# One decoder step on one core: keys and values of the sample group loaded in another order, the block compression as 64x64 matmuls, the norm boundaries interleaved otherwise

### Which function is being tuned?

```python
h, gate = modulated_norm(x, c, w_mod, b_mod, g_in)    # rmsnorm(x)*(1+scale)+shift
x = x + gate * rmsnorm(sublayer(h), g_out)
```

```python
blk = rows.reshape(B, nb, 32, N_KV, 64) + pe           # 18 blocks for each of 4 kv heads here
k_cb = gelu(blk.reshape(B, nb, N_KV, 32 * 64) @ w1) @ w2   # w1 is (2048, 64), w2 (64, 64)
```

### What was edited?

**Sample attention.** `kld` gets eight slots and all eight samples' keys are loaded in SP's place of the first four, during the attention loop. After the loop SP issues the values of samples 0 to 4, then the weights of `attn_out`'s first two units, then waits for the scores of all samples (`ksT` lies where the rest goes), then issues the values of samples 5 to 7, and then the other weights.

**Compression.** `w1` holds both c side by side without zeros, and is loaded at once. Each of the 32 products is now two of 64x64: partitions 0 to 63 and 64 to 127 of `RT` are multiplied apart. Even r go to the same half of `pn`, odd r to the other half of `pm[0]`; ACT copies the odd sum, and two products with the identity add it, crossed over. The zeroing of `w1b` on POOL is gone. Pieces 16 and 17 stand together behind `hidden(0)`, pieces 18 and 19 behind `hidden(1)`, and not in its middle. The second gelu and its products move behind the gates' product.

**Boundaries.** In each, the third piece's product, two tiles of the sum, its transposes, the other six tiles, and then the fourth piece. The 28 small products are cut into 10 and 18. Of the gates' pieces that followed the boundaries of layers' MLPs, one is now multiplied after the first of the unit's eight steps, one after the fourth.

```diff
-            for part, done, ld in (("k", "sk_tr", kld), ("v", "sv_done", vld)):
...
+            cached_rows(0, kld, range(NS))
+            sp.wait_ge(S["pair_done"], PAIRS)
+            sp.wait_ge(S["kvp_out"], 16 * 4)
+            cached_rows(1, vld, range(5))
+            sp.wait_ge(S["mod_done"], 22)
+            bout(0, True)
+            sp.wait_ge(S["s_sc"], 2)
+            cached_rows(1, vld, range(5, NS))
+            with sp.Fori(1, 4) as i:
+                bout(i, False)
...
-            def mod_boundary(q, m, extra=None):
+            def mod_boundary(q, m, extra=(lambda: None,) * 3):
 
                 mod_product(q, range(4))
                 norm_sum(m)
                 mod_product(q, range(4, KT))
                 mod_product(q + 1)
+                extra[0]()
                 mod_transpose(q)
                 mod_transpose(q + 1)
-                mod_pair(q + 2)
-                if extra is not None:
-                    extra()
-                norm_tiles(m + 1, range(KT))
+                mod_product(q + 2)
+                norm_tiles(m + 1, range(2))
+                mod_transpose(q + 2)
+                extra[1]()
+                norm_tiles(m + 1, range(2, KT))
+                mod_product(q + 3)
+                mod_transpose(q + 3)
+                extra[2]()
...
-                mod_product(gates)
-                mod_product(gates + 1)
+                def gate_products(k):
+                    if k in (1, 4):
+                        mod_product(gates + k // 4)
...
                 for r in range(32):
-                    if c == 1 and r == 16:
-                        mod_pair(18)
-                    last = mm(pn[:, 0:162], w1b[:, r, :], RT[:, :, r:2592:32], start=(r == 0), stop=(r == 31))
+                    for f in range(2):
+                        out = 64 * (f ^ (r % 2))
+                        last = mm((pn[out:out + 64, 0:162], pm[0][out:out + 64, 0:162])[r % 2], w1[64 * f:64 * f + 64, c, r, :],
+                                  RT[64 * f:64 * f + 64, :, r:2592:32], start=(r < 2), stop=(r == 31))
+                last.then_inc(S["hid_odd"], 1)
+                pe.wait_ge(S["odd_kept"], c + 1)
+                for f in range(2):
+                    src, out = slice(64 * f, 64 * f + 64), slice(64 - 64 * f, 128 - 64 * f)
+                    last = mm(pn[out, 0:162], ident[src, src], hodd[src, :], start=False, stop=True)
                 last.then_inc(S["hid_done"], 1)
...
             cached_pages(0)
             hidden(0)
...
+            mod_pair(16)
             cached_pages(1)
+            compressed(0)
             hidden(1)
...
+            mod_pair(18)
...
             last.then_inc(S["g_done"], 1)
+            compressed(1)
+            pe.wait_ge(S["cmp_kept"], 2)
...
-            mod_boundary(12, 3, extra=first_kept_rows)
...
+            mod_boundary(12, 3, extra=(first_kept_rows, lambda: block_bias(0, 10), lambda: block_bias(10, 28)))
...
             cmp_weights(0)
+            cmp_weights(1)
```

More of the change, by code:

```diff
@@ L211, in decoder_step @@
         a_at = put.pos[0]
-        w1b = put("w1b", 128, 32, 128)
+        w1 = put("w1", 128, 2, 32, 64)
         put = layer(a_at)
@@ L231, in decoder_step @@
         put = layer(n_at + NT * 4)
+        per_ = [put(f"per{c}", 32, 128) for c in range(2)]
+        hodd = put("hodd", 128, 162)
+        assert put.pos[0] <= n_at + 2 * NT * 4
+        put = layer(st_at)
         hx = put("hx", 128, 2, 80)
@@ L256, in decoder_step @@
         assert put.pos[0] <= n_end
-        put = layer(z_at + 16512)
-        vld = [put(f"vld{s}", 128, 4, 256) for s in range(4)]
         put = layer(h_at)
-        kld = [put(f"kld{s}", 128, 4, 256) for s in range(4)]
-        ksT = [put(f"ksT{s}", 128, 2, 512) for s in range(4)]
+        kld = [put(f"kld{s}", 128, 4, 256) for s in range(NS)]
         assert put.pos[0] <= h_at + 2 * KT * NT * 4
@@ L752, in _, with unit @@
             mod_pair(2)
-            def unit(phase, i, s, hi, lo, slot=None, waits=()):
+            def unit(phase, i, s, hi, lo, slot=None, waits=(), between=None):
                 n = UBASE[phase] + 2 * i + s
@@ L775, in unit, with phase @@
                 last.then_inc(S["unit_done"], 1)
-            def phase(name, hi, lo, waits=(), extra=None):
+            def phase(name, hi, lo, waits=(), extra=None, between=None):
                 def body(i, first):
                     for u in range(2):
-                        unit(name, i, u, hi, lo, waits=waits if first and u == 0 else ())
+                        unit(name, i, u, hi, lo, waits=waits if first and u == 0 else (),
+                             between=between if first and u == 0 else None)
                     if first and extra is not None:
@@ L1323, in _ @@
             root(1)
-            rows(6, 10)
-            squares(2, lambda k: [("x_updated", k + 2)])
+            rows(6, 8)
+            squares(2, lambda k: [("x_updated", k + 2)], between={0: 8})
             act.wait_ge(S["s_tr"], 1)
@@ L1328, in _ @@
             root(2)
+            rows(9, 10)
             act.wait_ge(S["s_taken"], 1)
@@ L1335, in _ @@
             root(3)
-            rows(12, 16)
-            squares(4, lambda k: [("x_updated", 9 + k + 2)])
+            rows(12, 14)
+            history_out(0)
+            squares(4, lambda k: [("x_updated", 9 + k + 2)], between={0: 14})
             root(4)
-            history_out(0)
+            rows(15, 16)
             sh, s_, _ = site(4)
@@ new lines, in _ @@
+            odd_half(0)
+            rows(16, 18)
+            gelu(0)
+            act.wait_ge(S["hid_done"], 1)
+            page_rows(1)
+            act.wait_ge(S["cmp_done"], 1)
+            fn(kcT[:, :, :], pnb[1][:, 0:160].rearrange("p (g n) -> p g n", g=2), ACT.Copy).then_inc(S["cmp_kept"], 1)
+            rest_of_rows(1)
+            odd_half(1)
+            act.wait_ge(S["hid_done"], 2)
+            act.wait_ge(S["gate_w_in"], 16)
+            fn(wg_hi[:, :, :], wg_raw[:, :, :], ACT.Copy).then_inc(S["wg_hi_s"], 1)
@@ L1407, in _ @@
+            rows(18, 20)
             sh, s_, _ = site(2)
@@ L1517, in _ @@
             root(5)
-            rows(22, 26)
-            squares(6, lambda k: [("x_updated", 18 + k + 2)])
+            rows(22, 24)
+            squares(6, lambda k: [("x_updated", 18 + k + 2)], between={0: 24})
             root(6)
+            rows(25, 26)
             ffn(1, 4)
@@ L1785, in _, with gelu @@
                 v.tensor_copy(dst, src).then_inc(S["tr_taken_v"], 1)
-            for c in range(2):
-                if c == 1:
-                    mods(18, 20)
+            def gelu(c):
                 dve.wait_ge(S["hid_done"], c + 1)
```

164 lines of the change are left out of this document (80 added, 84 removed).

### Where does the old version spend its time?

One profiled execution on the slowest core, in us unless ns is written; L12 is line 12 of the kernel. 1 busy time (PEld: TensorE's weight loads), 2 busy tenths in 40 slices (PEclk: granted clock), 3 DMA queues, 4 the chain that ended last, 5 costly groups with the idle time before them and its releaser, 6 DMA issues.

```text
span 1686.7 us, 32650 instructions
## 1 busy us (share of the span) xinstructions
PE 1546.0 (92%) x12345; PEld 1398.6 (83%) x12345; DVE 783.9 (46%) x1379; ACT 614.1 (36%) x1081; POOL 197.2 (12%) x209
## 2 busy tenths in 40 slices
PE   4889998999999999899879999975888999999996
PEld 3689995999999999699659655552867999999996
DVE  2524335666326662532031366654146664166724
ACT  3422333433323332343232466642335343233322
POOL 0001121011001112100003000000210110011120
PEclk9899999999999999999889999997989999999997
DMA  8453348233323335425923011514391233223321
GB/s 297 163 171 87 100 150 275 59 91 92 104 80 87 92 110 184 134 63 119 332 68 76 13 27 27 163 52 120 118 309 38 87 99 104 78 85 96 101 86 56
DMA packets 270472, 193.81 MB, mean 115 GB/s; under 512 B 32771, under 2 KB 236851, under 8 KB 270245
## 3 DMA queue, kind: packets, MB, share of 16 engines
q1 hardware_dynamic: 267761, 184.38, 36.4%
q10 hardware_dynamic: 2628, 8.33, 1.4%
HBM read 186.80 MB, written 10.45 MB: 117 GB/s over the span
## 4 chain that ended last, share of the span: by engine, by line
PE 82%; ACT 5%; DVE 4%; DMA 4%; issue 2%; SPq 2%; ACTq 0%; POOL 0%; DVEq 0%
PE pu L771 64%; PE pm L964 2%; PE pn L886 2%; PE pn L698 2%; ACT Pb L1442 2%; PE pu L977 2%; PE pu L714 1%; PE pu L726 1%; PE pu L988 1%; DMA w_raw<-in_a_w_in 1%; PE pu L954 1%; DMA mw_h<-in_mod_w 1%; DMA mw_z<-in_kv_mod_w 1%; DMA mw_z<-in_mod_w 1%; PE pn L954 1%
## 5 line engine op out<-in xcount | busy, mean ns | idle before, releaser
L771 PE MATMUL pu<-h_hi,w_hi 128*128 128x260 f32 x2240 | 457.6, 286 | 19.4 <-DVE h_lo L1638 10.1
L771 PE MATMUL pu<-h_hi,w_lo 128*128 128x260 f32 x2240 | 454.0, 285 | 0.0
L771 PE MATMUL pu<-h_lo,w_hi 128*128 128x260 f32 x2240 | 453.6, 284 | 0.0
L771 PEld LDWEIGHTS pu<-h_hi,w_hi 128*128 128x128 f32 x2240 | 348.6, 190 | 24.9 <-issue 8.3
L771 PEld LDWEIGHTS pu<-h_hi,w_lo 128*128 128x128 f32 x2240 | 348.1, 190 | 0.0
L771 PEld LDWEIGHTS pu<-h_lo,w_hi 128*128 128x128 f32 x2240 | 347.8, 190 | 0.0
L1664 DVE TENSOR_TENSOR w_lo<-w_raw,w_hi 128x1024 fp32r<-128x1024 f32 (+1 forms) x164 | 215.7, 1316 | 260.0 <-ACT w_hi L1132 212.2
L1132 ACT ACTIVATE w_hi<-w_raw 128x1024 fp32r<-128x1024 f32 (+1 forms) x158 | 176.0, 1117 | 79.2 <-PE pu L771 62.2
L771 PE MATMUL pu<-act_hi,w_hi 128*128 128x260 f32 x832 | 167.8, 283 | 0.1
L771 PE MATMUL pu<-act_hi,w_lo 128*128 128x260 f32 x832 | 167.5, 282 | 0.0
L771 PE MATMUL pu<-act_lo,w_hi 128*128 128x260 f32 x832 | 167.4, 282 | 0.0
(11 more groups left out here) (313 smaller groups left out, 1599.2 us busy)
## 6 DMA issues: line engine op xcount, KB each, us to landing
w_raw<-in_ffn_w_up SPq DMA_DIRECT2D x88, 512.0 KB, 3.8
mw_z<-in_mod_w SPq DMA_DIRECT2D x14, 2048.0 KB, 13.0
w_raw<-in_ffn_w_down SPq DMA_DIRECT2D x32, 704.0 KB, 4.6
w_raw<-in_a_w_in SPq DMA_DIRECT2D x24, 512.0 KB, 3.8
mw_w<-in_mod_w SPq DMA_DIRECT2D x6, 2048.0 KB, 12.8
mw_h<-in_mod_w SPq DMA_DIRECT2D x4, 2048.0 KB, 11.6
w_raw<-in_w_kv SPq DMA_DIRECT2D x12, 512.0 KB, 3.7
w_raw<-in_a_w_out SPq DMA_DIRECT2D x8, 512.0 KB, 3.7
```

Source lines behind the costliest of these rows:

```text
L771: last = mm(pu[slot][:, PSO + HALF * c:PSO + HALF * (c + 1)], w[:, k, :], h[:, k, HALF * c:HALF * (c + 1)], start=(k == 0 and w is w_hi[s] ...
```

### What were the times without the change?

| | |
|---|---|
| median of 3 runs | 1695.39 us (1695.04 to 1697.68) |
| profiled execution | 1688.48 us |
| its span, first to last instruction | 1686.7 us |
| mean granted clock of PE | 0.962 of 2.4 GHz |
| PE busy, in 12345 matmuls | 1546.0 us, 92% |
| DVE, ACT, POOL busy | 46%, 36%, 12% |

### What happened to the run time?

The edit saved 2.7% of the run time.

The changed kernel takes 1649.96 us (median of 3 runs, 1649.9 to 1652.34) for 1695.39: a ratio of 0.9732, 95% interval 0.9713 to 0.9751, or 45.4 us less. The forecast was 1643, with 1636 to 1650 as the likeliest case's own range: the result lies at the upper edge of it. The profiled execution took 1652.34 us, with a span of 1650.5, 36.1 us less than the profiled one of before.

What follows compares the result with a forecast made beforehand. PE, 82% of the chain of waits (DMA 4%), was taken to bound the kernel. Terms of -19.8, -22.9, -7.3, -0.3 and -2.0 sum to -52.3 us: 1688.5 to 1636.2, median 1643; likeliest range 1636 to 1650, with rivals 1633 to 1660.

Steps and rivals of the forecast that it cites:

- compression, K to norm: Compression: with shorter products and the reordered pieces, the norm behind it starts at 851.2 for 873.48, 22.3 us earlier.
- sample attention: Sample attention: waits for keys and values go, and attn_out comes at 1162.8 for 1185.76, -22.9 us.
- last boundary: Last boundary: norm 9.0 us earlier without the wait for the 2 MB piece, less 1.7 for half clock; -7.3 us.
- first boundary: First boundary: the sum ends with tile 7, norm 1.5 us earlier, less 1.2 for half clock; -0.3 us.
- second boundary: Second boundary: sum and norm some 1.1 us earlier, 18 of 28 small products behind it end sooner; -2 us.
- Quadrants: Compression: four 64x64 tiles side by side bring a hidden's products to 10.5 us, 11.6 with its tail, for 17.9.
- rival A: Compression: quadrants overlap only two wide, hidden takes 18.1 + 1.1 us, gain 6.5 for 19.8, time 1656; chance 0.18.
- Landed 19.3 us later, at 819.2, now 820.5.: Compression, second piece behind hidden(0): SP 1.3 us later, landing as long after issue as before, PE waits for it.
- So ends 17.5 us after it.: Second gelu's products, moved ahead of the queries: end 17.5 us after the norm's start for 15.0, costing 2.5 (0 to 4).
- Rival B: Boundaries give nothing: products behind the sum and between its tiles lower the clock; 9.6 us lost, time 1653; chance 0.10.
- C: Compression: quadrants run one after another, each waiting for its weights; 62 us a hidden, time 1744; chance 0.03.
- D: Sample attention: values still come late, which would need more than 7 us of delay on SP; chance 0.02.

Runs made afterwards that it cites:

- e1: The changed kernel run once more with no edit; median 1651.97 us, ratio 0.975 to the kernel before.
- e6: The kernel before with the sample attention's part of the change alone; median 1672.58 us, ratio 0.9862 to the kernel before.
- e8: The kernel before with the compression's part of the change alone; median 1685.00 us, ratio 0.9944 to the kernel before.
- E10: The changed kernel with each product reading 81 neighbouring columns of RT from each half instead of every 32nd; 1654.65 us in a single run.
- E9: The changed kernel with products of odd and even r in the same two quadrants, at most two side by side; 1665.25 us in a single run.
- E11: The changed kernel with the two row tiles writing to two PSUM banks instead of sharing one; 1652.62 us in a single run.
- E2: The changed kernel with ACT's four output DMAs issued later, behind the exponential of the gates; median 1643.64 us, ratio 0.971 to the kernel before.
- E3: The changed kernel with the weights of both hiddens issued earlier, in the kv phase; median 1645.69 us, ratio 0.9715 to the kernel before.
- e4: The changed kernel with POOL's first two query weight splits waiting for the second gelu on DVE; median 1648.80 us, ratio 0.9729 to the kernel before.
- e5: The changed kernel with the edits of E2, E3 and e4 together; median 1640.87 us, ratio 0.9686 to the kernel before.
- E7: The kernel before with the three boundaries' parts of the change alone; median 1684.31 us, ratio 0.9943 to the kernel before.

### Why was the prediction right, and where it missed?

The direction and the main mechanisms were right, and the median came within 7 us (1643 for 1650). That it came so near is in part luck. The sums were made against the profiled executions, and there the forecast was -52.3 for -36.1 measured: 16 us too much, with three terms missed in the same direction, for which a range of 7 us to each side had no room. By its own terms, from the profiled executions:

| term | forecast | measured |
|---|---|---|
| compression, K to norm | -22.3 | -17.4 (e1 -17.8) |
| norm to queries | +2.5 | +7.0 |
| first queries at 1.2 GHz | 0 | +2.5 |
| sample attention | -22.9 | -21.3 (e6 -21.4) |
| last boundary | -7.3 | -7.9 |
| first boundary | -0.3 | +1.0 |
| second boundary | -2.0 | -2.2 |
| ahead of the first boundary, untouched | 0 | +2.4 |
| **sum** | **-52.3** | **-35.9** |

The last row but one is chance: the kernel before came to that boundary's first piece at 262.66 us in its profile, the changed one at 265.03, and e1 and e6 to e8, which are the same up to there, at 263.46 to 265.19. It is only a quarter of the 9.3 us by which the medians' difference (45.4) exceeds the profiles' (36.1). Those 9.3 are that the profile before lay 6.9 us below its median and the one after 2.4 above; the executions' spread goes with their mean granted clock (see the experiments), but where in the kernel these microseconds lie isn't settled.

**Quadrants.** Right in mechanism, size and reason. A `hidden` took 11.2 us with its tail where the forecast had 11.6. The pace is set by the stride (E10 shows it), and the gain comes from four wide in place of two (E9 shows it; rival A's 18.1 for the products would have been 17.7). By the rule that the prediction took from the Trainium skill (TensorEngine Tiling (Array Packing), Restrictions and Gotchas), row tiles that share a bank can't be active at once and this would have been rival A. The measurement decides against it here: 10.1 us with shared and 10.0 with separate banks (E11). Another page of the Trainium skill (PSUM — Partial Sum Buffer, PSUM bank collisions raise a hardware error) reports such collisions for writes from different row tiles to one bank and one group of 32 partitions; the two products of an r go to different halves, so this form of the rule and the runs agree. On the stride, the Trainium skill (SBUF — State Buffer, Door 1: The DMA port swizzle) says that reads are at full rate only if two or more of them fall in one line of 16 bytes; at 128 bytes apart none do, and E10's 0.50 against 0.30 us agrees.

**"Landed 19.3 us later, at 819.2, now 820.5."** This is the first step that failed. SP was 3.0 us late, not 1.3: I had counted six DMAs at the cost of any, and the two of `w2b` took 2.05 us each. And the 19.3 us weren't a constant of the piece. It shared some 400 GB/s with ACT's outputs, and from a later issue it needed 22.4. PE then waited until 826.46, and its piece ran at 1.2 GHz, which the forecast had at full clock (1.7 us). E2 and E3 show both halves. I had read the landing as a time, where the windows of the earlier trace rows had given 365 GB/s for it.

**"So ends 17.5 us after it."** The chain was right: with POOL held back e4 has 17.6. What was missing is POOL. Its two splits of query weights ran in the same 5 us and held two DVE products for 2.3 us each. The Trainium skill (SBUF — State Buffer, Who interferes with whom) has this: a DVE instruction with two inputs in SBUF and a POOL instruction that reads SBUF take the same ports in turn, each for its whole length. The trace agrees, 2.24 and 2.35 for 0.33 us; I hadn't applied it to the moved gelu. The range for this term, 0 to 4, didn't hold 7.0. In the kernel before, the second gelu (0.33 us a product) stood where POOL was idle.

**Queries.** The forecast had no clock term here, although it had one for the same idle time at the boundaries. PE idled for 5.5 us behind the gates' product, and 2.5 us were paid. A shorter wait doesn't reliably buy them back: the same instructions took 13.28 us in e4 and 14.49 in e5, and 13.49 in e8, where the wait was as long as in the changed kernel.

**Sample attention.** The keys' and values' waits went as forecast. The 1.6 us that are missing are in its end: the last `h_lo` at 1155.59 took 2.07 us beside POOL's splits of `attn_out` weights, where it took 0.33 before. It looks like E4's case, but was not tried by itself.

**Boundaries.** The last one's norm came 9.07 us sooner (9.0). The gates' pieces cost 1.2 for the forecast's 1.7. At the first its norm gained 1.6 (1.5) and the pieces cost 2.5 where the forecast had 1.2. Rival B as a whole is ruled out by E7 and by the sum over tiles, which ran at full clock in the first and the last boundary (1.14 us for the four products of a tile, at the pace of the earlier trace rows). In the second its mechanism did occur: behind the 10 small products the granted clock was 0.65 from 703 to 706 us, and the sum's other 24 products took 7.21 us, where all 32 had taken 7.18. At the pace of before they would have taken 5.4, so the small products between the tiles cost some 1.8 us (an estimate from these rows), and that boundary gained 2.2 in spite of it.

**Rivals.** C and D didn't occur: 0.08 us an instruction against the 0.30 that C needed, and no wait for `vld`.

### What carries over to other kernels?

When a transfer is waited for, ask what else its engines carry and when it is issued, not only how long it took last time. Three microseconds of later issue became five of later landing (e1 against e3) and six against the kernel before, and moving another engine's outputs out of its way gave 8 of the 9 us gained. Before small products are moved to a new place, look what the neighbouring engines do in that place. A stage that is off the chain still makes PE idle at its end, and the clock takes its share afterwards. And a sum made against one profiled execution is to be checked against that execution's stages: a median that agrees can hide misses.

### What did the runs show of the hardware?

- A product whose moving operand is read at every 32nd element took 0.50 us, and with neighbouring columns 0.30 (162 columns in both, four quadrants side by side); 128 of them 10.1 and 4.6 us. 
- Two quadrants wide and the full 128x128 tile of before took the same 17.7 to 17.9 us for a `hidden`.
- A DVE product of two 160-column operands took 0.33 us alone and 2.24 to 2.35 beside POOL's splits, and ended within 0.2 us of them.
- The DMA of a 16 KB half of `w2b` took 1.1 to 2.1 us of SP's queue, that of the 512 KB of `w1` 0.62 to 0.70. While they were loaded the DMA engines moved only 160 GB/s (785 to 795 us in e1), where page loads, pieces and outputs together reached 400.
- A 2 MB piece landed 14.2 us after its issue without ACT's 3.1 MB of outputs beside it, and 19.3 to 22.4 with them, the longer the sooner they followed it (E3).
